# Splitting weights into high and low parts two quarters at a time

## The diff under test

A helper gives the width of each split: one for the first four quarters of the kernel, and after them two at every even quarter and none at every odd one. A split of width two waits until both slots are free, processes 1024 columns in one operation and raises its semaphore by two.

```diff
+def split_width(pos, n):
+
+    if pos.q == 0 and n < 4:
+        return 1
+    return 0 if (pos.q + n) % 2 else 2
...
             def split(pos, n):
 
+                width = split_width(pos, n)
+                if width == 0:
+                    return
                 slot, val = pos.raw(n)
                 if (pos.q + n) % 4 == 0:
                     act.wait_ge(sem(f"raw_in{slot}"), val)
                 if pos.q + n >= RING:
-                    act.wait_ge(sem("quarter_done"), pos.val(n - RING + 1))
-                off = ((pos.q + n) % 4) * 512
-                act.activation(hi[:, pos.slot(n), :], raw[:, slot, off:off + 512],
-                               ACT.Copy).then_inc(sem("hi_ready"), 1)
+                    act.wait_ge(sem("quarter_done"), pos.val(n + width - RING))
+                off, s = ((pos.q + n) % 4) * 512, pos.slot(n)
+                act.activation(flat(hi[:, s:s + width, :]), raw[:, slot, off:off + 512 * width],
+                               ACT.Copy).then_inc(sem("hi_ready"), width)
...
             def split(pos, n):
 
+                width = split_width(pos, n)
+                if width == 0:
+                    return
                 slot = pos.raw(n)[0]
-                dve.wait_ge(sem("hi_ready"), pos.val(n + 1))
-                off = ((pos.q + n) % 4) * 512
-                dve.tensor_tensor(lo[:, pos.slot(n), :], raw[:, slot, off:off + 512],
-                                  hi[:, pos.slot(n), :].bitcast(F32), ALU.subtract).then_inc(sem("lo_ready"), 1)
+                dve.wait_ge(sem("hi_ready"), pos.val(n + width))
+                off, s = ((pos.q + n) % 4) * 512, pos.slot(n)
+                dve.tensor_tensor(flat(lo[:, s:s + width, :]), raw[:, slot, off:off + 512 * width],
+                                  flat(hi[:, s:s + width, :]).bitcast(F32), ALU.subtract).then_inc(sem("lo_ready"), width)
```

## The computation

```python
def reference(x, p, w_in, b_in, ...):
    h = x
    mix = hybrid_mixer(h, pos, w_in, b_in, ...)
    h = layer_norm(DEEPNORM_ALPHA * h + mix, ln_mix_g, ln_mix_b)
    ffn = swiglu(h, w_ffn_gate, w_ffn_up, w_ffn_down)
    ple = jax.nn.sigmoid(h @ w_ple_gate + b_ple_gate) * (p @ w_ple_proj)
    h = layer_norm(DEEPNORM_ALPHA * h + ffn + ple, ln_ffn_g, ln_ffn_b)

def hybrid_mixer(h, pos, w_in, b_in, ...):
    proj = h @ w_in + b_in
    ...
    o_att = sliding_window_sink_attention(aq, ak, av, att_sinks)
    qkv = jax.nn.silu(causal_depthwise_conv(...))
    ...
    o_dn = gated_delta_rule_chunked(q, k, v, g, beta)
    o_dn = gated_rms_norm(o_dn, dz, dn_norm_g)
    ...
    merged = jax.nn.sigmoid(ga) * y_att + jax.nn.sigmoid(gb) * y_dn
    return merged @ w_out

def swiglu(h, w_gate, w_up, w_down):
    return (jax.nn.silu(h @ w_gate) * (h @ w_up)) @ w_down
```

## Where the time went without the edit

| What | Value |
|---|---|
| time (median of three) | 1971.06 us |
| span of the profiled execution | 1968.8 us |
| TensorE matmul busy | 1940.8 us (99%) |
| VectorE busy | 1289.1 us (65%) |
| ScalarE busy | 984.7 us (50%) |
| span 138 to 686 us (the DeltaNet loop): TensorE, VectorE, ScalarE busy | 546.2, 455.4, 295.0 of 548 us |
| span 1200 to 1600 us (feed-forward): TensorE, VectorE, ScalarE busy | 400.0, 223.6, 197.6 of 400 us |
| mean granted TensorE clock | 0.997 |

### Profiler output for the unedited kernel

The page is one execution under the profiler, slowest core; times in us unless marked ns, Lnnn a source line. Parts: engine busy times, 40 slices in busy tenths (PEclk is TensorE's granted clock), DMA queues, the critical chain, the costliest instruction groups (busy, mean ns, idle before and its releaser), DMA issues.

```text
span 1968.8 us, 30310 instructions
## 1 busy us (share of the span) xinstructions
PE 1940.8 (99%) x10837; PEld 1691.3 (86%) x10837; DVE 1289.1 (65%) x2362; ACT 984.7 (50%) x1930; POOL 28.4 (1%) x52
## 2 busy tenths in 40 slices
PE   8999999999999999999999999999999999999996
PEld 7889999999999988888888788888888888888885
DVE  6558788888878856565566697555555555555554
ACT  4446455545545535454444464544544444544442
POOL 1000000000000000000000000000000000000000
PEclk9999999999999999999999999999999999999998
DMA  8666455345445446566556555665555555665551
GB/s 314 198 159 182 124 127 147 107 118 149 111 128 133 161 142 243 193 198 199 191 191 240 172 192 188 197 201 185 187 191 191 192 192 182 223 204 195 194 195 68
DMA packets 203603, 349.51 MB, mean 178 GB/s; under 512 B 6704, under 2 KB 72448, under 8 KB 202512
## 3 DMA queue, kind: packets, MB, share of 16 engines
q1 hardware_dynamic: 200272, 334.13, 51.6%
q0 software_dynamic: 3264, 14.47, 4.5%
HBM read 344.19 MB, written 2.10 MB: 176 GB/s over the span
## 4 chain that ended last, share of the span: by engine, by line
PE 95%; DVE 2%; ACT 1%; issue 1%; DMA 0%; DVEq 0%; SPq 0%
PE dense L549 23%; PE dense L551 23%; PE dense L550 23%; PE dense L537 6%; PE dense L539 6%; PE dense L538 6%; PE chain L675 1%; PE chain L696 1%; PE chain L766 1%; PE chain L951 0%; ACT sE L1145 0%; PE chain L776 0%; PE chain L784 0%; DMA raw<-in_w_in_dram 0%; PE chain L639 0%
## 5 line engine op out<-in xcount | busy, mean ns | idle before, releaser
L1306 DVE TENSOR_TENSOR lo<-raw,hi 128x512 fp32r<-128x512 f32 x1256 | 849.9, 690 | 502.3 <-ACT hi L994 500.0
L994 ACT ACTIVATE hi<-raw 128x512 fp32r<-128x512 f32 x1256 | 780.7, 631 | 694.0 <-PE dense L551 622.9
L549 PE MATMUL dense<-hi,xh 128*128 128x512 f32 x1376 | 539.8, 392 | 1.9 <-DVE xl L1839 1.1
L551 PE MATMUL dense<-lo,xh 128*128 128x512 f32 x1376 | 535.9, 389 | 0.0
L550 PE MATMUL dense<-hi,xl 128*128 128x512 f32 x1376 | 535.5, 389 | 0.0
L549 PEld LDWEIGHTS dense<-hi,xh 128*128 128x128 f32 x1376 | 258.4, 188 | 55.2 <-DVE xl L1839 2.0
L551 PEld LDWEIGHTS dense<-lo,xh 128*128 128x128 f32 x1376 | 258.2, 188 | 54.2
L537 PE MATMUL dense<-xh,hi 128*128 128x256 f32 x1024 | 304.4, 297 | 0.0
L550 PEld LDWEIGHTS dense<-hi,xl 128*128 128x128 f32 x1376 | 258.5, 188 | 52.5
L539 PE MATMUL dense<-xh,lo 128*128 128x256 f32 x1024 | 289.6, 283 | 0.0
L538 PE MATMUL dense<-xl,hi 128*128 128x256 f32 x1024 | 289.3, 283 | 0.0
(11 more groups left out here) (290 smaller groups left out, 1521.5 us busy)
## 6 DMA issues: line engine op xcount, KB each, us to landing
raw<-in_w_in_dram SPq DMA_DIRECT2D x116, 1024.0 KB, 5.1
raw<-in_w_ffn_gate_dram SPq DMA_DIRECT2D x44, 1024.0 KB, 5.1
raw<-in_w_ffn_up_dram SPq DMA_DIRECT2D x44, 1024.0 KB, 5.1
raw<-in_w_ffn_down_dram SPq DMA_DIRECT2D x44, 1024.0 KB, 5.0
raw<-in_w_br_att_dram SPq DMA_DIRECT2D x16, 1024.0 KB, 5.0
raw<-in_w_br_dn_dram SPq DMA_DIRECT2D x16, 1024.0 KB, 5.0
raw<-in_w_out_dram SPq DMA_DIRECT2D x16, 1024.0 KB, 5.0
raw<-in_w_ple_gate_dram SPq DMA_DIRECT2D x16, 1024.0 KB, 5.0
```

Of the source, the lines that this page charges most:

```text
L549: pe.matmul(o, ah, hi[:, s, :], start=(k == 0), stop=False)
L551: mm = pe.matmul(o, ah, lo[:, s, :], start=False, stop=(k == nk - 1))
L994: act.activation(hi[:, pos.slot(n), :], raw[:, slot, off:off + 512], ACT.Copy).then_inc(sem("hi_ready"), 1)
L1306: dve.tensor_tensor(lo[:, pos.slot(n), :], raw[:, slot, off:off + 512], hi[:, pos.slot(n), :].bitcast(F32), ALU.subtract).then_inc(sem("lo ...
```

## Measured

The kernel now needs 0.56% more time.

The kernel with the change took 1981.89 us (median of four runs, 1981.67 to 1982.7) against 1970.86 us for the kernel before on the same chip: 11.0 us more, a ratio of 1.0056 with a 95% interval of 1.0044 to 1.0068. The forecast was 1970.0 us, between 1965.5 and 1974.5.

The account below looks back on a forecast made before the run. TensorE, 99% busy, was taken to set the pace. From 1971.1 us, 1.4 us of softmax waits came off and 0.5 us at the start was added: near 1970, forecast 1970.0 us, between 1965.5 and 1974.5.

Parts of the forecast that it names:

- Nearly all of it lies off the path: Whole kernel: most saved splitting work would not shorten the time, as TensorE does the same matmuls and waits for the same counts.
- TensorE's 99%: TensorE's busy share in the profile before the change, taken as the sign that TensorE sets the pace.
- six quarters of lead: Ring of eight quarters: with pairs split one quarter nearer to use, about six quarters of lead would be left.
- The way to a slower kernel: DeltaNet loop: longer VectorE operation before inverse steps, six levels of eight pairs, costs 20 us, ending at 1991 us; slower 0.13.
- 0.12 us of slack: Inverse step: its product ended at 353.91 us and TensorE used it at 354.03 us; subtracted from the 0.54 us.
- The 1.4 us of waits for the first softmax half: DeltaNet loop: seven TensorE waits of attention transposes for VectorE could vanish, as odd steps have no split before softmax work.
- The 0.5 us for a quarter delayed at the start of the kernel: Kernel start: a pair can delay a quarter by about 0.5 us, against the 0.7 us wait there.
- the 94 and 81 us estimated: Whole kernel: work that pairs would save, some 94 us on VectorE and 81 us on ScalarE.
- the 0.15 us that I had taken from the durations: VectorE: saving per pair, from 690 ns for 512 columns and an estimated 1.23 us for 1024.

## Looking back

### Why the prediction was wrong

**The main cause.** The change moves the second quarter of every pair on VectorE to the head of an even step, and in the DeltaNet loop VectorE executes it ahead of that step's result, for which TensorE waits. With VectorE's subtractions alone put back to one quarter per step, and ScalarE left with its pairs, the kernel took 1972.66 us and not 1981.89 us, and the seven turns that the change had lengthened from 68.9 to 70.2 us went back to 68.9 us. With the wide subtraction kept and only moved behind the work of its step, it took 1968.37 us.

**"Nearly all of it lies off the path" was the step that failed.** It was argued from TensorE's 99% and from six quarters of lead: the low parts themselves would be there in time. They were: TensorE's one recorded matmul wait for a low part fell from 0.7 to 0.3 us, and behind the loop the time did not move (1302.1 us before, 1302.0 us after). Seven weight loads after the change are listed as waiting for a low part, 0.385 us each; but before the change the weight loads stop for the same 0.385 us once a turn, behind the product of the softmax halves with the values, and no low part is named there. But VectorE also makes results that TensorE uses within one quarter, and in program order the splits stand in front of them. For a split the lead counts, and for what is queued behind it the slack of that result. TensorE's 99% before did not show that there was room, nor even that nothing waited: at the fourth level of the inverse TensorE already stood some 0.2 us for VectorE (0.34 us from the start of the last matmul of its quarter to the product, where matmuls follow each other by 0.12 us), in stops too short for the list of matmul waits.

**The way to a slower kernel had the right mechanism, the wrong size and too small a chance.** It named the longer VectorE operation in front of an inverse step, 0.54 us more less 0.12 us of slack, at six levels of eight pairs: 20 us, with slower given 0.13. At the fourth level just this happened: the subtraction ahead of the result went from 0.68 to 1.22 us and TensorE stood 0.60 us. The 0.12 us were no slack but the hand-over from VectorE to TensorE, which took 0.13 us also where TensorE stood waiting, and the level became longer by the whole 0.54 us. But only two of the six levels show waits, in seven turns and not eight (14 waits, 7.2 us in all); the fifth lost 0.11 us, and at the others VectorE arrives before TensorE's product does, and the wide operation fits in. At the first level, 0.69 us longer, VectorE works off a backlog, and the quarter that should have come a step later stands in front as well: three pairs in 3.48 us, where single quarters make it five in 3.09 us. The other 0.29 us of that level are there with ScalarE's pairs alone. A later result of the delta rule, `bv`, which also has a pair in front, cost 0.18 us, and the first softmax half gave 0.28 us back. In all 1.3 us a turn, 8.9 us in seven turns.

**The 1.4 us of waits for the first softmax half came back, as forecast.** Those seven waits are gone after the change, and the matmuls behind them come 0.28 us earlier a turn, 2.0 us in all; with ScalarE's pairs alone it is the same. They could not show against the new ones.

**The 0.5 us for a quarter delayed at the start of the kernel was the wrong place.** The first quarters gave 0.2 us back. Ahead of the seven turns 2.3 us were lost all the same. At 64 us VectorE's pair stood in front of gate values that TensorE needed, and cost 0.7 us. In the first turn of the loop VectorE stood for the high parts of a pair and subtracted it ahead of the scaling of the second softmax half, and TensorE waited 1.52 us. With VectorE's subtractions alone put back to one quarter per step, 1.2 us stayed, and this kernel differs from the one before in ScalarE's pairs alone. With both engines' pairs kept and the subtraction moved behind the work of its step, the wait for the second half was gone: ScalarE's later pairs cost this time only where VectorE waits for them ahead of a result.

**The savings were real and worth nothing where they were.** Pairs save 83 us of recorded time on VectorE and 115 us on ScalarE, against the 94 and 81 us estimated; neither engine bounds the stages behind the loop.

**The width itself was not the cause.** With the same two quarters at the same steps in two narrow operations the kernel took 1985.44 us: as badly placed, and longer. The Trainium skill, page "Perfetto Trace Analysis", section "Optimizing Scalar/DVE Operations", advises that where ScalarE and VectorE are not saturated but cause bubbles on other engines, breaking up instructions may let work complete sooner. By that rule the pair should be broken up again, and the runs agree only when the second piece also goes back behind the step's result (1972.66 us), not when the pieces stay together (1985.44 us).

### What to carry to other kernels

An engine that is half idle can still be on the path: before work is merged or moved forward on it, look at what stands behind that work in its program, when each such result is ready and when it is used, and compare that gap with the time added. A gap that is no longer than the hand-over itself (0.12 us here) is no room, even if the list of waits does not have it. Batch what has a long lead, but put it behind the results that another engine needs within the step. Here the same wide operation cost 11.0 us ahead of them, and behind them the kernel was 2.4 us faster than before.

### What the runs showed of the hardware that I had not expected

VectorE's operations in a row overlap, so the recorded duration is not what one more costs. One subtraction of 512 columns is recorded with 0.69 us, but five in a row took 3.09 us, (3.09 - 0.69) / 4 = 0.60 us for each further one; three of 1024 took 3.48 us, (3.48 - 1.22) / 2 = 1.13 us for each further one. Merging two thus saves 2 x 0.60 - 1.13 = 0.07 us of a busy VectorE, half of the 0.15 us that I had taken from the durations, and the pair of narrow ones measured 1.29 us against 1.22 us says the same. The Trainium skill, page "Perfetto Trace Analysis", section "Optimizing Scalar/DVE Operations", gives some 60 ns of overhead for a VectorE instruction on SBUF, and says that profiled latency is about twice that because the second half overlaps with the next instruction. The 0.07 us here agrees.
